# Spreading the projection of the next head over a whole iteration, in a two-branch recurrent block on eight cores

## What was changed

The projection of an A head (from the second on) begins at step -21 of the iteration ahead of its own, three slots early, and ends at step 39: a group of full width takes 8 steps of two matmuls, one of half width 3 steps of five or six. The convolution follows each of k, q and v as it ends. SiLU, norms and transposes start at step 40 as before, at new steps, and with the four groups of `m` (now of two column tiles, 32 matmuls in one step, four times an iteration) all go through bank `f2`; `f0` and `f1` hold the projection alone. The squares for the norms are written into the KN and QN buffers instead of the RAW ones; q has RAW 1, k and v have RAW 0. The SiLU of the gate `g` now comes ahead of those of k, q and v. The projection of the first head and those of the B heads keep their steps.

```diff
-        g += in_row(('k', 'q', 'v', 'g'), h)
-        g += [(4, 6, 'f1', ('nk', h, 0)), (4, 7, 'f2', ('nk', h, 1)), (5, 1, 'f1', ('nk', h, 2)),
-              (5, 6, 'f1', ('nq', h, 0)), (5, 7, 'f2', ('nq', h, 1)),
-              (6, 1, 'f1', ('tv', h, 0)), (6, 2, 'f2', ('tv', h, 1)), (6, 4, 'f1', ('tk', h, 0)), (6, 5, 'f2', ('tk', h, 1))]
-        if it >= 0:
-            g += [(4, 2, 'f0', ('m', it, 0))]
...
+ABATCH = 40
...
+        def in_row(kinds, h, at, wide, narrow):
+            n = 0
+            for kind in kinds:
+                for p, (c0, c1) in enumerate(parts(kind)):
+                    k = wide if c1 - c0 == 512 else narrow
+                    t[(kind, h, p)] = (z + at, k, 'f%d' % (n % 2))
+                    at += k
+                    n += 1
...
+            if h == 0:
+                in_row(('k', 'q', 'v', 'g'), h, 0, 4, 2)
+            else:
+                in_row(('k', 'q', 'v', 'g'), h, -21, 8, 3)
+            for i, at in enumerate((5, 7, 9)):
+                one(ABATCH + at, 'f2', ('nk', h, i))
+            for i in range(2):
+                one(ABATCH + 13 + 2 * i, 'f2', ('nq', h, i))
+                one(ABATCH + 17 + 2 * i, 'f2', ('tk', h, i))
+                one(ABATCH + 21 + 2 * i, 'f2', ('tv', h, i))
...
+        if 0 <= it <= 7:
+            for i, at in enumerate((3, 12, 20, 34)):
+                one(at, 'f2', ('m', it, i))
...
-                    per = 16 // steps_of(g)
-                    for kc in range(per * k, per * k + per):
+                for kc in range(16 * k // steps, 16 * (k + 1) // steps):
...
-                if h <= 7 and s == 4 and u == 0:
+                if h <= 7 and 8 * s + u == ABATCH:
+                    if h >= 3:
+                        e.wait_ge(sem('f2_fr'), FPOS[('ea', h - 3, 1)] + 1)
+                    for p in range(2):
+                        g = ('g', h, p)
+                        evac_wait(g)
+                        e.activation(GR[h % 3][:, opart(p)], PS[FBANK[g]][:, 0:HLEN[p]], AF.Silu).then_inc(sem(FBANK[g] + '_fr'), 1)
                     if h >= 1:
                         e.wait_ge(sem('f2_ps'), FPOS[('tv', h - 1, 1)] + 1)
                     for i in range(3):
```

More of the change, by code:

```diff
@@ new lines, with fills, one @@
+COL = {'q': (0, 1), 'k': (8, 1), 'v': (16, 1), 'g': (24, 1), 'bq': (32, 1), 'bk': (36, 1),
+       'bv0': (40, 2), 'bv1': (41, 2), 'bo0': (48, 2), 'bo1': (49, 2)}
+ABATCH = 40
+def fills():
+    t = {}
+    for it in range(-1, 13):
+        z = 64 * it
+        def in_row(kinds, h, at, wide, narrow):
[6 more added lines that the diff above has]
+                    n += 1
+        def one(at, bank, g):
+            t[g] = (z + at, 1, bank)
+        if it <= 6:
+            h = it + 1
+            if h == 0:
[8 more added lines that the diff above has]
+                one(ABATCH + 21 + 2 * i, 'f2', ('tv', h, i))
+        elif it <= 10:
+            b = it - 7
+            in_row(('bk', 'bv0', 'bv1', 'bq', 'bo0', 'bo1'), b, 0, 4, 2)
+            for i, bank in enumerate(('f1', 'f2', 'f0')):
+                one(48 + i, bank, ('btk', b, i))
+            for i, bank in enumerate(('f1', 'f2', 'f0', 'f1')):
+                one(52 + i, bank, ('btv', b, i))
+        if 0 <= it <= 7:
+            for i, at in enumerate((3, 12, 20, 34)):
+                one(at, 'f2', ('m', it, i))
+        if 1 <= it <= 8:
+            one(25, 'f2', ('ea', it - 1, 0))
+            one(29, 'f2', ('ea', it - 1, 1))
+        if it >= 9:
+            for j in range(4):
+                one(25 + 2 * j, 'f2', ('eb', it - 9, j))
+    return t
@@ L101, in count_fill @@
+FILLS = fills()
+FORDER = sorted(FILLS, key=lambda g: FILLS[g][0])
 def count_fill():
@@ L104, in count_fill, with at_step @@
     pos, bank = {}, {}
[L105 to L109, removed]
+    for g in FORDER:
+        b = FILLS[g][2]
+        pos[g] = n[b]
+        bank[g] = b
+        n[b] += 1
     return pos, bank
 FPOS, FBANK = count_fill()
-ADA1 = 32
[L117 to L137, removed]
+def at_step(t):
+    return (t // 8, t % 8)
+STEPS, ENDED, CTR, CONV = {}, {}, {}, {}
+for _g in FORDER:
+    _t, _k, _b = FILLS[_g]
+    for _i in range(_k):
+        STEPS.setdefault(at_step(_t + _i), []).append((_g, _i))
+    if _g[0] in COL:
+        ENDED.setdefault(at_step(_t + _k), []).append(_g)
+    if _g[0] in ('k', 'q', 'v') and _g[2] == len(parts(_g[0])) - 1:
+        CTR[at_step(_t + _k)] = (_g[1], 'kqv'.index(_g[0]))
+        for _i in range(3):
+            CONV[at_step(_t + _k + 1 + _i)] = (_g[1], 'kqv'.index(_g[0]), _i)
+ADA1 = 32
 def last_uses():
@@ L159, in weight_order @@
     w = [(('ada', c), (-100, 0)) for g in range(4) for c in list(range(4 * g, 4 * g + 4)) + list(range(16 + 4 * g, 20 + 4 * g))]
[L160 to L168, removed]
+    for g in FORDER:
+        if g[0] in COL and g[2] == 0:
+            last = FILLS[(g[0], g[1], len(parts(g[0])) - 1)]
+            w.append((('in', COL[g[0]][0] + COL[g[0]][1] * g[1]), at_step(last[0] + last[1] - 1)))
+        elif g[0] == 'm':
+            for j in range(2):
+                w.append((('ada', ADA1 + 8 * g[1] + 2 * g[2] + j), at_step(FILLS[g][0])))
     seen = {}
@@ L183, in used_up @@
 def used_up():
-    done, n, j = [], 0, 0
+    done, n = [], 0
     for i, (key, at) in enumerate(WL):
@@ L190, in used_up @@
         if key[0] == 'ada' and i >= ADA1:
[L191 to L194, removed]
+            j = key[1] - ADA1
+            done.append(('f2_ps', FPOS[('m', j // 8, j % 8 // 2)] + 1))
+            continue
         n += 1
@@ L399, in wb @@
         return WB[i % NR]
[L401 to L407, removed]
+    RVT = RAW[1]
     def par2(c0, n):
@@ L695, in build @@
     CWI = [1, 0, 2]
[L696 to L701, removed]
     def sp_mix(e):
@@ L747, in pool_mix @@
             for u in range(8):
[L748 to L756, removed]
+                if it <= 6 and 8 * s + u in (ABATCH + 2, ABATCH + 10):
+                    i = 8 * s + u - ABATCH > 2
+                    if h >= 2:
+                        e.wait_ge(sem('kq_ps'), 8 * (h - 1))
+                    e.wait_ge(sem('slu'), 3 * h + 1 + i)
+                    if i == 0:
+                        e.tensor_tensor(KN[h % 2][:], Y3[0][:], Y3[0][:], ALU.mult).then_inc(sem('sq'), 1)
+                    else:
+                        e.tensor_tensor(QN[h % 2][:], Y3[1][:, NE:NT], Y3[1][:, NE:NT], ALU.mult).then_inc(sem('sq'), 1)
                 if 0 <= n < NA and u == 3:
@@ L814, in pe_fill @@
+        for g, k in STEPS.get((n, u), []):
+            kind, h, half = g
+            bank = FBANK[g]
+            if kind in COL:
+                c0, c1 = parts(kind)[half]
+                w, steps = c1 - c0, FILLS[g][1]
+                i = WI[('in', COL[kind][0] + COL[kind][1] * h)]
+                if k == 0:
                     e.wait_ge(sem('w%d' % (i % NR)), 16 * (i // NR + 1))
-                    if j == 0:
+                    if FPOS[g] > 0:
                         e.wait_ge(sem(bank + '_fr'), FPOS[g])
+                for kc in range(16 * k // steps, 16 * (k + 1) // steps):
+                    ins = e.matmul(PS[bank][:, 0:w], wb(i)[:, kc, :], hT[:, kc, c0:c1], start=kc == 0, stop=kc == 15)
+                if k == steps - 1:
+                    ins.then_inc(sem(bank + '_ps'), 1)
+            elif kind == 'm':
+                e.wait_ge(sem(bank + '_fr'), FPOS[g])
+                for j in range(2):
+                    i = WI[('ada', ADA1 + 8 * h + 2 * half + j)]
+                    e.wait_ge(sem('w%d' % (i % NR)), 16 * (i // NR + 1))
@@ L827, in pe_fill @@
                 c0, c1 = parts(kind[1])[half]
-                o = 0 if kind == 'nk' else NE
-                e.matmul(PS[bank][:, 0:c1 - c0], ONESB[:], sqb(h)[:, c0 - o:c1 - o], start=True, stop=True).then_inc(sem(bank + '_ps'), 1)
+                sq = KN[h % 2][:, c0:c1] if kind == 'nk' else QN[h % 2][:, c0 - NE:c1 - NE]
+                e.matmul(PS[bank][:, 0:c1 - c0], ONESB[:], sq, start=True, stop=True).then_inc(sem(bank + '_ps'), 1)
             elif kind in ('tk', 'tv'):
@@ L1095, in act_mix @@
                     if kind in ('k', 'q', 'v'):
[L1096 to L1101, removed]
+                        if p == 0 and kind == 'k' and gh >= 1:
+                            e.wait_ge(sem('conv'), 3 * gh)
+                        if p == 0 and kind == 'q' and gh >= 1:
                             e.wait_ge(sem('qn'), gh)
+                        if p == 0 and kind == 'v':
+                            e.wait_ge(sem('conv'), 3 * gh + 1)
                         evac_wait(g)
-                        e.activation(RAW[j % 2][:, c0:c1], ps[:, 0:c1 - c0], AF.Copy).then_inc(sem(FBANK[g] + '_fr'), 1)
-                if h <= 7 and (s, u) in ((1, 2), (2, 0), (3, 2)):
-                    i = s - 1
+                        e.activation(RAW[kind == 'q'][:, c0:c1], ps[:, 0:c1 - c0], AF.Copy).then_inc(sem(FBANK[g] + '_fr'), 1)
+                if (n, u) in CTR:
+                    gh, i = CTR[(n, u)]
```

(88 more changed lines are left out.)

## The program it belongs to

```python
proj = h @ w_in
aqkv = conv_centred(aqkv, conv_w)
aq, ak, av = jnp.split(jax.nn.silu(aqkv).astype(f32), 3, axis=-1)
aq = l2norm(aq.reshape(bn, t, H_A, DK_A)); ak = l2norm(...); av = ...
# per head, per direction, chunks of 64
kb = kc * bc[..., None]
lower = jnp.where(strict, jnp.einsum('bnhik,bnhjk->bnhij', kb, kc) * decay, 0.0)
sol = lax.linalg.triangular_solve(lower + eye, rhs, left_side=True, lower=True, unit_diagonal=True)
u, w = sol[..., :dv], sol[..., dv:]
def step(s, xs):
    v_new = u_i - jnp.einsum('bhck,bhkv->bhcv', w_i, s)
    o = jnp.einsum('bhck,bhkv->bhcv', qg_i, s) + jnp.einsum('bhij,bhjv->bhiv', attn_i, v_new)
    s = s * jnp.exp(gl_i)[..., None, None] + jnp.einsum('bhck,bhcv->bhkv', kd_i, v_new)
ya = rmsnorm(oa_f + flip(oa_b), norm_a) * jax.nn.silu(ag)
```

## Where the time went without the edit

| | |
|---|---|
| median of 3 runs | 2444.14 us (2442.47 to 2447.99) |
| profiled execution | 2440.88 us, span 2439.3 us |
| cores | 2426.9 to 2439.3 us, granted clock 0.816 to 0.825 |
| PE / DVE / ACT / POOL busy | 80% / 47% / 36% / 16% of the span |

### Its profile

How to read it: one execution, slowest core, us unless ns; L and a number is a source line. 1 busy time by engine, 2 the same in 40 slices (tenths; PEclk the granted TensorE clock), 3 DMA queues, 4 the chain that set the end, 5 groups by cost and what they waited for, 6 DMA issues and landing times.

```text
span 2439.3 us, 39995 instructions; the slowest of 8 cores (2426.9 to 2439.3 us)
## 1 busy us (share of the span) xinstructions
PE 1943.7 (80%) x12660; PEld 1220.6 (50%) x12660; DVE 1135.2 (47%) x3089; ACT 874.5 (36%) x2078; POOL 387.8 (16%) x632
## 2 busy tenths in 40 slices
PE   2246787787878787878988996596799999999993
PEld 0133565655555555655654442144366666566562
DVE  2415557565656565565657778725421111221106
ACT  1124646465555655564634334224311000111000
POOL 0112222222222322222210000011011110111000
PEclk8567768595958677676978986598899999999997
DMA  8983453535354444444454422199467666656552
GB/s 232 154 134 54 65 74 56 91 54 82 56 85 57 73 74 65 71 68 74 70 90 69 65 49 42 32 201 171 70 115 127 106 102 104 101 100 103 98 101 104
DMA packets 109527, 222.10 MB, mean 91 GB/s; under 512 B 9584, under 2 KB 62064, under 8 KB 109328
## 3 DMA queue, kind: packets, MB, share of 16 engines
q0 software_dynamic: 46224, 167.99, 42.9%
q1 hardware_dynamic: 63104, 51.55, 10.1%
HBM read 372.61 MB, written 14.86 MB: 159 GB/s over the span
## 4 chain that ended last, share of the span: by engine, by line
PE 63%; DVE 13%; issue 9%; DMA 7%; ACT 6%; DVEq 1%; POOL 0%; another core or an unknown queue 0%; ACTq 0%; SPq 0%; POOLq 0%
PE ps_f L1600 18%; PE ps_s L1600 12%; PE ps_f L801 11%; PE ps_i L945 5%; DMA wb<-w_ada 3%; PE ps_j L957 3%; PE ps_i L949 3%; DMA x<-xT 2%; DMA wb<-w_out 2%; PE ps_s L907 1%; PE ps_s L906 1%; ACT cqp L1016 1%; DVE oo L1287 1%; PE ps_s L908 1%; PE ps_s L894 1%
## 5 line engine op out<-in xcount | busy, mean ns | idle before, releaser
L801 PE MATMUL ps_f<-hT,wb 128*128 128x512 bf16 (+1 forms) x2240 | 464.2, 351 | 1.4 <-DMA wb<-w_in 1.3
L1016 ACT ACTIVATE cqp<-ps_i 128x512 fp32r<-128x512 f32 (+1 forms) x320 | 176.5, 551 | 319.7 <-PE ps_i L949 311.7
L1600 PE MATMUL ps_f<-yT,wb 128*128 128x256 bf16 (+1 forms) x1536 | 263.0, 330 | 18.7 <-ACT yT L1650 11.5
L801 PEld LDWEIGHTS ps_f<-hT,wb 128*128 128x128 bf16 x2240 | 206.6, 101 | 134.3 <-issue 26.0
L1600 PEld LDWEIGHTS ps_f<-yT,wb 128*128 128x128 bf16 x1536 | 151.0, 99 | 126.1 <-issue 32.8
L1600 PE MATMUL ps_f<-rtb,wb 128*128 128x512 bf16 (+1 forms) x1248 | 209.9, 327 | 0.0
L945 PE MATMUL ps_i<-cqp 128*128 128x128 f32 x512 | 140.4, 365 | 80.4 <-ACT cqp L1016 78.7
L1718 DVE TENSOR_TENSOR rtb<-rl 128x512 bf16<-128x512 f32 (+1 forms) x128 | 66.4, 556 | 274.4 <-ACT rl L1676 274.4
L1600 PE MATMUL ps_s<-yT,wb 128*128 128x512 bf16 (+1 forms) x1024 | 177.9, 332 | 9.9 <-DMA wb<-w_out 9.9
L1353 DVE TENSOR_TENSOR chr<-chr,ps_j 128x256 fp32r<-128x256 f32 x192 | 80.3, 418 | 226.4 <-PE ps_j L957 224.9
L1558 POOL DMA_DIRECT2D wb<-w x136 | 71.7, 528 | 625.8 <-PE ps_f L1600 372.9
(11 more groups left out here) (300 smaller groups left out, 3334.7 us busy)
## 6 DMA issues: line engine op xcount, KB each, us to landing
wb<-w POOLq DMA_DIRECT2D x136, 512.0 KB, 5.2
wb<-w_ada POOLq DMA_DIRECT2D x96, 512.0 KB, 9.2
wb<-w_in POOLq DMA_DIRECT2D x56, 512.0 KB, 7.6
bc<-scr_fm SPq DMA_DIRECT2D x128, 128.0 KB, 8.1
wb<-w_out POOLq DMA_DIRECT2D x32, 512.0 KB, 12.6
x<-xT SPq DMA_DIRECT2D x4, 2560.0 KB, 40.5
st_Cn<-stgb SPq DMA_DIRECT2D x32, 128.5 KB, 2.6
st_delta<-stg SPq DMA_DIRECT2D x64, 64.0 KB, 4.8
```

Of the source, the lines that this page charges most:

```text
L801: ins = e.matmul(PS[bank][:, 0:w], wb(i)[:, kc, :], hT[:, kc, c0:c1], start=kc == 0, stop=kc == 15)
L1016: e.activation(CQP[k % 2][:, 0:w].rearrange("p a d n -> p (a d n)").bitcast(F32R), PS['i'][:, 0:256 * w], AF.Copy)._wait_ge(sem('i_mm'), 6 ...
L1600: ins = e.matmul(PS[BK[j]][:, 0:HLEN[p]], wb(i)[:, kc, :], rhs, start=first and kc == 0, stop=last and kc == 15)
```

## Timing with the edit

Slower: a run takes 5.1% more time than it did.

The kernel takes 2572.5 us (median of 4 runs) where it took 2443.3 us beside it: the ratio is 1.0509, with a 95% interval of 1.0491 to 1.0527. It is slower by about 5%, some 124 us by the ratio (129 us between the two medians), and the forecast of 2368 us lies on the wrong side.

The account below looks back on a forecast made before the run. The chain of dependent steps, no single engine, was taken to fill an iteration. Eight slots of 108 us plus 5 and 5 give 118 instead of 128 us, in seven iterations: 2444 - 76 = about 2368 us, range 2300 to 2480.

Parts of the forecast that it names:

- The sum: Per iteration at full clock: TensorE some 76 us, VectorE 77, ScalarE 72; none fills it alone, the chain of dependent steps does.
- if the clock stays up through most of an iteration: Condition on the per-iteration sum, in which TensorE has 49 + 22 us and a few for edges, some 76 us at full clock.
- one fall an iteration, behind the SiLU burst: Clock falls behind the SiLU burst in each iteration: 5 us added for the wait and 5 for a stretch at half clock.
- its strongest way to the other side: Two matmuls a step leave all slots at clock 0.50: about 20 us a slot, 160 an iteration, about 2665 us; slower 0.30.
- a slot of 13 to 14 us where it was 16: Slots of an iteration shorten because two matmuls cost 0.5 us and mostly fit under the copy; eight slots are 108 us.
- an iteration of 118 us instead of 128: Eight slots of 108 us, plus 5 us for the SiLU wait and 5 at half clock, in seven iterations.
- the gain of 70 to 80 us: Total saving over seven iterations; the first projection and group B keep their steps.
- the bound of the half with the projection: In the half of an iteration with the projection, TensorE is the limit: busy 49.3 of 56 us at clock 0.99.
- the work itself to be unchanged: Nothing is removed; 160 matmuls a head move from the TensorE-bound half into the gaps of the other.
- the smaller risk: New waits on the single bank f2; no size given.
- The SiLU burst stays: The burst remains in each iteration; TensorE had waited 4.1 us for it and the clock fell behind it.

## Looking back

### Why the prediction failed

The change spreads the 160 projection matmuls of a head from half of an iteration over all of it. The kernel went from 2443 to 2573 us, ratio 1.0509 (1.0491 to 1.0527), where 2368 us had been forecast.

**The main cause.** The spread took away TensorE's full clock, and weights came late besides. Nearly all of the loss lies in the part of the run in which the A heads are worked, the A stretch: 1150 us instead of 1020 in the profiled runs.

- The spread takes the full clock of TensorE away. With the loads of weights in time the kernel still took 2520 us (three runs, 2510 to 2540), ratio 1.0303, at a granted clock of 0.68 in the A stretch; the same with the projection back in the first half of the iteration (and the matmuls of the second modulation, `m`, in the second half again) took 2469 us, ratio 1.0088, at 0.74. The difference is 53 us by the ratios and 43 us by the A stretches of the profiled runs. That the clock is the cause was shown by issuing every projection matmul of the spread kernel twice: with 1120 more matmuls the clock went from 0.68 to 0.90, TensorE's busy time in the A stretch from 920 down to 887 us, and the kernel from 2520 down to 2454 us.
- Late loads cost 50 us by the ratios and 63 by the A stretches. Seven waits of 5.4 to 6.7 us for `w_in`, the weights of the projection, and four for `w_ada`, those of `m` (12.4, 11.6, 1.4 and 1.0 us), add up to 68 us; with the `m` groups moved so that no tile is loaded just ahead of its use, the kernel went from 2571 to 2520 us.
- The rest, about 22 us, stays when the spread is undone. A second bank for the norms and transposes took back perhaps 7 us of it (2461 us); what the rest is was not found.

With 18 us of uncertainty in the ratio 1.0303, it is open which of the first two parts is the larger.

**The steps that failed.** The sum rested on "if the clock stays up through most of an iteration". It does not: the clock of the A stretch fell from 0.74 to 0.69, and was below that of before even without late loads. The prediction counted one fall an iteration, behind the SiLU burst, and 5 us for it. In fact the clock falls several times in an iteration, once with no wait ahead of it longer than 0.41 and 0.61 us, where thinly filled steps had TensorE busy 5.0 of 6 us at full clock. At half clock the same work fills it, and the clock mostly rises again, but not always: in the spread kernel with loads in time it stayed at 0.50 from 529 to 565 us, with TensorE busy 34.5 of these 36 us. What decides the moment of a rise was not found. The prediction named this loss of the clock as its strongest way to the other side, with all slots at half clock and 2665 us; what happened lies between, and 0.30 was too small a chance for it. Nor did the forecast have a row that showed thin steps at full clock for long; the halves of before were dense at 0.99 and thin at 0.50, and that pairing was the warning.

A second term failed with it: a slot of 13 to 14 us where it was 16, and so an iteration of 118 us instead of 128. With every projection matmul issued twice the condition was met, a clock of 0.91 over six iterations, and an iteration still took 131.4 us; before the change it took 132.4 us at 0.73 (the 128 us were a window a little shorter than an iteration). In that kernel each step had four matmuls of fill and not two; no run had a whole iteration of two a step at full clock, but the step and the slot shown below were no shorter with two than with four. So the gain of 70 to 80 us would hardly have been there even with the clock held.

The Trainium skill, in "TensorE: Matmul & The Clock Gate", section "A second HAM failure mode: psum-queue depth-cycling", describes a kernel that cycles through PSUM banks, where frequent micro-idles between groups of matmuls make the clock swing between its two levels. The runs here agree on the swing behind short waits: 0.90 and 0.50 in neighbouring windows of 8 us, with waits of 0.41 and 0.61 us ahead of the fall. The section before it, "HAM oscillation — how this bites in real kernels", ties the fall to a wait for a transfer; here the waits for transfers in the A stretch came out but for one of 3.4 us, and the clock stayed at 0.68, so the swing did not need them.

**The dense half was not bound as thought.** The prediction called TensorE the bound of the half with the projection, since it was busy 49.3 of 56 us. A step of four matmuls of fill at full clock, before:

```profile
616.98 0.44 PE L945 MATMUL ps_i<-cqp 128*128 128x128 f32 x2
617.25 0.39 PE L949 MATMUL ps_i<-cqp 128*128 128x128 f32 x2
617.48 0.39 PE L957 MATMUL ps_j<-chr,cqp 128*128 128x128 f32 x2
617.71 1.04 PE L801 MATMUL ps_f<-hT,wb 128*128 128x512 bf16 x4
618.42 0.38 PE L945 MATMUL ps_i<-cqp 128*128 128x128 f32 x1
```

and one of two, in the spread kernel with loads in time:

```profile
635.18 0.44 PE L935 MATMUL ps_i<-cqp 128*128 128x128 f32 x2
635.46 0.39 PE L939 MATMUL ps_i<-cqp 128*128 128x128 f32 x2
635.68 0.39 PE L947 MATMUL ps_j<-chr,cqp 128*128 128x128 f32 x2
635.91 0.60 PE L802 MATMUL ps_f<-hT,wb 128*128 128x512 bf16 x2
636.62 0.41 PE L935 MATMUL ps_i<-cqp 128*128 128x128 f32 x2
```

From the first matmul of one round to that of the next both take 1.44 us (618.42 - 616.98 and 636.62 - 635.18): in such a step the chain over ScalarE's copy sets the length, and four matmuls fit beside it. Taking two away saves nothing there, and it leaves idle time at full clock. A whole slot says the same. This is the first slot of the sixth A iteration, at full clock in both kernels, before with four matmuls a step and after the change with two (and one group of `m`):

```profile
882.76:896.04 13.28, 12.78 (x93) 8.55 (x93) 8.09 (x28) 7.71 (x21) 3.08 (x5) 1.00 0.25 26
```

```profile
974.31:988.28 13.97, 11.31 (x111) 7.79 (x110) 8.89 (x28) 8.01 (x21) 4.30 (x7) 1.00 0.69 115
```

TensorE is busy 1.5 us less, and the slot is no shorter. Over the whole stretch, four matmuls in each step even give 1027 us for the A heads and two give 1087, the denser one at the higher clock.

**Costs that were not looked for.** The prediction held the work itself to be unchanged and named bank `f2` as the smaller risk. It did not follow the ring of five weight buffers. The tile of `v` took 10 steps and now takes 19, the `m` groups placed behind it put the tile of `g` five places after it, and that tile can't be fetched meanwhile; this could be read from the source before anything ran: last use of `v` at step 27, first use of `g` at step 28, and a load of `w_in` takes 7.6 us on the page of before. Nor did it ask what the convolution, which follows each of k, q and v, holds up at its new place: with the loads in time TensorE waited 22.9 us for VectorE's update of the scan's state behind it, where it had waited 2.7 us. The bank did cost something, but only about 0.3 points, with overlapping intervals.

**What held.** The SiLU burst stays, as said, and the waits for ScalarE's copies and VectorE's additions did shrink: by 13 and 20 us over the whole run. It was too little to pay for the clock.

### What to carry to other kernels

Where TensorE's clock depends on how closely it is kept busy, work that fills gaps has a second worth, and a stretch with a dense half at full clock and a thin half at half clock can beat an even one (2469 against 2520 us here): before moving work out of a dense part, ask what clock the rest would run at, and check that the dense part was not already getting the work for nothing beside a dependent chain. If a row pairs density with clock, price the change at both levels. And when a step list is stretched, recompute for every buffer of a ring the distance from the last use of its content to the first use of the next, in steps and in the time of a load.

### What the runs showed of the hardware

- More matmuls made the kernel faster: 1120 redundant ones took the granted clock of the A stretch from 0.68 to 0.90, TensorE's busy time there from 920 to 887 us, and the kernel from 2520 to 2454 us.
- The clock fell behind waits of only 0.41 and 0.61 us in the kernel with two matmuls a step, while in the one with four it stayed at 1.00 from 488 to 512 us, across two waits of 0.56 and 1.21 us. The length of a single wait did not decide it.
- TensorE busy nearly all the time did not always bring the clock back at once: it stayed at 0.50 from 529 to 565 us of the kernel with two matmuls a step, busy 34.5 of 36 us.
